# Adaptation products moved from TensorE to VectorE, attention jobs taken by head, masks written behind the scores

### Which function is being tuned?

```python
# first block, each layer
mod = c_act @ w_ada[l] + b_ada[l]           # c_act: (1, 1024); w_ada[l]: (1024, 6144)
shift1, scale1, gate1, shift2, scale2, gate2 = jnp.split(mod, 6, axis=-1)
o_mla = causal_softmax_attention(q_mla, k_mla, v_mla, mla_scale)   # 8 heads, 96 wide
o_sb = stick_breaking_attention(q_sb, k_sb, v_sb)                  # 8 heads, 64 wide
o_mb = moba_attention(q_mb, k_mb, v_mb)                            # 8 heads, 64 wide
# causal: sc = where(kpos <= qpos, q k^T * scale, -1e30); p = softmax(sc); o = p v

# second block, each layer: 4 query heads on 2 key heads, 64 wide
o_att = silu(z) * attention(q, [kc, k], [vc, v])     # tokens: 512 keys
oc_att = silu(zc) * attention(qc, kc, vc)            # context, first layer only: 256 keys
```

### What was edited?

Three things. The last eight units (group 2) of `w_ada` of layer 0, and of layer 1, are folded by VectorE at every second step from 18 on, where TensorE took them as row units at steps 18 to 27; each group gets one sum. A job of the second block is now one head with both halves of its 256 queries, where it was one half of the queries for two heads. And in MoBA and MLA the mask is added behind each score product, head by head, where all four masks were written first and the score products alternated between the two heads.

```diff
--- before.py
+++ after.py
@@ -72,14 +72,13 @@
 
 START_UNITS = [(0, "ada", n) for n in range(8)]
 L1 = N_CHUNKS
-TURNS = ([(at, (0, "ada", 8 + n), n % 3 if at < 10 else n % 2)
-          for n, at in enumerate((2, 2, 2, 6, 6, 6, 10, 10, 18, 18, 21, 21, 24, 24, 27, 27))] +
+TURNS = ([(at, (0, "ada", 8 + n), n % 3) for n, at in enumerate((2, 2, 2, 6, 6, 6, 10, 10))] +
          [(FF + at, (0, "mod2", n), n if at == 0 else 2) for n, at in enumerate((0, 0, 0, 4, 7, 10, 13, 16, 21, 24, 27))] +
-         [(L1, (0, "mod2", 11), 2)] +
-         [(L1 + at, (1, "ada", 16 + n), n % 2) for n, at in enumerate((18, 18, 21, 21, 24, 24, 27, 27))] +
-         [(L1 + FF, (1, "mod2", n), n) for n in range(3)] +
+         [(L1, (0, "mod2", 11), 2)] + [(L1 + FF, (1, "mod2", n), n) for n in range(3)] +
          [(L1 + FF + 4 + 4 * ((n + 1) // 2), (1, "mod2", 3 + n), n % 3) for n in range(9)])
-FOLDS = [(FF + 2 + 2 * n, (1, "ada", n), n % 2) for n in range(15)] + [(L1 + 2, (1, "ada", 15), 1)]
+FOLDS = ([(18 + 2 * n, (0, "ada", 16 + n), n % 2) for n in range(8)] +
+         [(FF + 2 + 2 * n, (1, "ada", n), n % 2) for n in range(15)] + [(L1 + 2, (1, "ada", 15), 1)] +
+         [(L1 + 18 + 2 * n, (1, "ada", 16 + n), n % 2) for n in range(8)])
 
 SUM_LAG = 3
 
@@ -882,8 +881,7 @@
             def by_half(bank):
                 return bank[:].rearrange("p (h t) -> p h t", h=NH)
 
-
-            jobs = [(s, p, i) for s in range(SEQ2) for p in range(2) for i in range(2)]
+            jobs = [(s, h) for s in range(SEQ2) for h in range(4)]
             job_step, job_lag = ([9 + 2 * n for n in range(8)], 2) if ctx_out else ([6, 8, 10, 12], 1)
 
             def job_stages(n):
@@ -932,9 +930,10 @@
 
                 name, e = key
                 if name == "att":
-                    s, p, i = jobs[e]
-                    c = slice(s * S + i * P, s * S + (i + 1) * P)
-                    return silu["za"][:, p, c], lambda part: results(2 + p, part)[:, c]
+                    s, h = jobs[e]
+                    r = slice(HD * (h % 2), HD * (h % 2) + HD)
+                    c = slice(s * S, (s + 1) * S)
+                    return silu["za"][r, h // 2, c], lambda part: results(2 + h // 2, part)[r, c]
                 gate_, first_ = {"pool_out": ("zp", 6), "fourier_out": ("zf", 0), "zc": ("zc", 4)}[name]
                 at = O_TILE[first_ + e * NH]
                 return silu[gate_][:, halves(e), 0:T], lambda part: (
@@ -1051,21 +1050,21 @@
                               stop=True).then_inc(ssq2_done.sem, 1)
 
                 def scores(n):
-                    s, p, i = jobs[n]
+                    s, h = jobs[n]
                     if n == 0:
                         reach(pe, qk_ready, len(groups))
                         reach(pe, k_moved, 2)
                         wait_evacuated2(pe, unit_no["v", 0])
-                    if n:
-                        reach(pe, prob2_ready, 2 * n)
-                    for e in range(2):
-                        r = slice(HD * e, HD * e + HD)
-                        keys = (qk[r, 2, :] if p == e else k_other[r, :])[:, s * S:2 * S]
-                        pe.matmul(s_bank[e][:, 0:2 * S - s * S], qk[r, p, s * S + i * P:s * S + (i + 1) * P], keys,
+                    r = slice(HD * (h % 2), HD * (h % 2) + HD)
+                    keys = (qk[r, 2, :] if h // 2 == h % 2 else k_other[r, :])[:, s * S:2 * S]
+                    for i in range(2):
+                        if n:
+                            reach(pe, prob2_ready, 2 * n - 1 + i)
+                        pe.matmul(s_bank[i][:, 0:2 * S - s * S], qk[r, h // 2, s * S + i * P:s * S + (i + 1) * P], keys,
                                   start=True, stop=True).then_inc(scores2_done.sem, 1)
 
                 def by_keys(n):
-                    s = jobs[n][0]
+                    s, h = jobs[n]
                     for i in range(2):
                         reach(pe, prob2_ready, 2 * n + i + 1)
                         if n:
@@ -1075,15 +1074,16 @@
                         last.then_inc(second2_done.sem, 1)
 
                 def values(n):
-                    s, p, _ = jobs[n]
+                    s, h = jobs[n]
                     if n:
                         reach(pe, o_read, n)
                     nk = 4 - 2 * s
-                    reach(pe, prob2_t_ready, 2 * n + 2)
-                    for t in range(nk):
-                        for e in range(2):
-                            last = pe.matmul(o_bank[HD * e:HD * e + HD, 0:P], v2[:, 2 * s + t, HD * p:HD * p + HD],
-                                             prob2_t[e][:, t * P:(t + 1) * P], start=t == 0, stop=t == nk - 1)
+                    for i in range(2):
+                        reach(pe, prob2_t_ready, 2 * n + i + 1)
+                        for t in range(nk):
+                            last = pe.matmul(o_bank[HD * (h % 2):HD * (h % 2) + HD, i * P:(i + 1) * P],
+                                             v2[:, 2 * s + t, HD * (h // 2):HD * (h // 2) + HD],
+                                             prob2_t[i][:, t * P:(t + 1) * P], start=t == 0, stop=t == nk - 1)
                     last.then_inc(values2_done.sem, 1)
 
                 def unit(n):
@@ -1454,9 +1454,11 @@
                     dve.tensor_tensor(place(1), part, place(0).bitcast(F32), ALU.subtract).then_inc(result_low.sem, 1)
 
                 def after_values(n):
+                    s, h = jobs[n]
                     part, _ = result_part(("att", n))
                     reach(dve, values2_done, n + 1)
-                    dve.tensor_tensor(part, part, o_bank[:, 0:P], ALU.mult).then_inc(result_ready.sem, 1)
+                    dve.tensor_tensor(part, part, o_bank[HD * (h % 2):HD * (h % 2) + HD, 0:S], ALU.mult).then_inc(
+                        result_ready.sem, 1)
                     reach(dve, result_ready, result_no["att", n] + 1)
                     dve.nop().then_inc(o_read.sem, 1)
                     low(("att", n))
@@ -1689,31 +1691,29 @@
                                 wait_evacuated(pe, RING[base + UKV] + e)
                             reach(pe, rope_done, rope_no[UKV - 1] + 1)
                             reach(pe, kpe_spread, 1)
-                    if branch != SB:
-
-
-                        for i in range(2):
-                            reach(pe, prob_ready, 2 * n - 1 + i)
-                            for at in (0, S):
-                                pe.matmul(s_bank[i][:, at:at + P], keep.ident_bf[:], keep.neg_bf[:], start=at == 0,
-                                          stop=False, skip_group_check=True)
-                        at = [(slice(64 * i, 64 * i + 64), pair) if branch == MB else (slice(0, QK), 2 * pair + i)
-                              for i in range(2)]
-                        heads = [(s_bank[i], q[r, t, :], kk[r, t, :]) for i, (r, t) in enumerate(at)]
-                        for s, qh, kh in heads:
-                            pe.matmul(s[:, 0:P], qh[:, 0:P], kh[:, 0:P], start=False, stop=True, skip_group_check=True)
-                        for s, qh, kh in heads:
-                            pe.matmul(s[:, P:P + S], qh[:, P:S], kh, start=False, stop=True,
-                                      skip_group_check=True).then_inc(scores_done.sem, 1)
-                        return
                     for i in range(2):
                         if n:
 
                             reach(pe, prob_ready, 2 * n - 1 + i)
-                        qh, kh = q[64 * i:64 * i + 64, pair, :], kk[64 * i:64 * i + 64, pair, :]
+                        if branch == MLA:
+                            qh, kh = q[0:QK, 2 * pair + i, :], kk[0:QK, 2 * pair + i, :]
+                        else:
+                            qh, kh = q[64 * i:64 * i + 64, pair, :], kk[64 * i:64 * i + 64, pair, :]
                         s = s_bank[i]
-                        pe.matmul(s[:, 0:S], kh[:, 0:P], qh, start=True, stop=True)
-                        last = pe.matmul(s[:, S:S + P], kh[:, P:S], qh[:, P:S], start=True, stop=True)
+                        if branch == SB:
+
+                            pe.matmul(s[:, 0:S], kh[:, 0:P], qh, start=True, stop=True)
+                            last = pe.matmul(s[:, S:S + P], kh[:, P:S], qh[:, P:S], start=True, stop=True)
+                        else:
+
+                            pe.matmul(s[:, 0:P], qh[:, 0:P], kh[:, 0:P], start=True, stop=False,
+                                      skip_group_check=True)
+                            pe.matmul(s[:, 0:P], keep.ident_bf[:], keep.neg_bf[:], start=False, stop=True,
+                                      skip_group_check=True)
+                            pe.matmul(s[:, P:P + S], qh[:, P:S], kh, start=True, stop=False,
+                                      skip_group_check=True)
+                            last = pe.matmul(s[:, S:S + P], keep.ident_bf[:], keep.neg_bf[:], start=False,
+                                             stop=True, skip_group_check=True)
```

### Where does the old version spend its time?

The page is one execution under the profiler, slowest core; times in us unless marked ns, Lnnn a source line. Parts: engine busy times, 40 slices in busy tenths (PEclk is TensorE's granted clock), DMA queues, the critical chain, the costliest instruction groups (busy, mean ns, idle before and its releaser), DMA issues.

```text
span 1526.9 us, 25376 instructions
## 1 busy us (share of the span) xinstructions
PE 1427.3 (93%) x10680; PEld 1288.0 (84%) x10680; DVE 824.6 (54%) x1256; ACT 756.1 (50%) x1229; POOL 174.4 (11%) x96
## 2 busy tenths in 40 slices
PE   5999889998999998998899989999999999999988
PEld 2888778998899998997798988999998777788878
DVE  3446755546666566467745566544463544318552
ACT  3465445654545444554465545544543445425462
POOL 0001110011000000001100110000002423134321
PEclk9999999999999999999999999999999999999989
DMA  8954456455778794641745455976442221122420
GB/s 312 361 179 154 136 188 217 149 187 166 248 281 305 271 329 169 223 139 53 263 166 180 152 192 192 331 232 208 164 149 69 71 83 58 54 91 83 137 84 29
DMA packets 196148, 269.31 MB, mean 176 GB/s; under 512 B 7101, under 2 KB 175810, under 8 KB 189762
## 3 DMA queue, kind: packets, MB, share of 16 engines
q1 hardware_dynamic: 196034, 267.68, 51.2%
HBM read 266.61 MB, written 1.05 MB: 175 GB/s over the span
## 4 chain that ended last, share of the span: by engine, by line
PE 75%; DVE 12%; ACT 6%; issue 2%; POOL 2%; SPq 1%; DMA 1%; DVEq 0%; ACTq 0%; POOLq 0%
PE first_dense L1620 12%; PE first_dense L1624 11%; PE first_dense L1622 11%; PE first_dense L995 5%; PE first_dense L997 5%; PE first_dense L998 5%; DVE first_w_lo L543 3%; PE first_misc L226 2%; PE first_s L1620 2%; PE first_s L1624 2%; PE first_s L1622 2%; PE first_dense L1785 2%; ACT first_w_hi L537 1%; PE first_o L1620 1%; PE first_t L1620 1%
## 5 line engine op out<-in xcount | busy, mean ns | idle before, releaser
L543 DVE TENSOR_TENSOR first_w_lo<-first_raw,first_w_hi 128x1024 fp32r<-128x1024 f32 (+2 forms) x308 | 370.4, 1210 | 328.5 <-ACT first_w_hi L537 326.9
L537 ACT ACTIVATE first_w_hi<-first_raw 128x1024 fp32r<-128x1024 f32 (+2 forms) x308 | 314.9, 1029 | 278.1 <-PE first_dense L1624 128.3
L1620 PE MATMUL first_dense<-first_h_parts,first_w_hi 128*128 128x256 f32 x1312 | 376.9, 287 | 10.4 <-DVE first_sq L2175 6.5
L1622 PE MATMUL first_dense<-first_h_parts,first_w_hi 128*128 128x256 f32 x1312 | 371.8, 283 | 0.0
L1624 PE MATMUL first_dense<-first_h_parts,first_w_lo 128*128 128x256 f32 x1312 | 371.8, 283 | 0.0
L1620 PEld LDWEIGHTS first_dense<-first_h_parts,first_w_hi 128*128 128x128 f32 x1312 | 251.8, 192 | 23.5 <-issue 13.6
L1622 PEld LDWEIGHTS first_dense<-first_h_parts,first_w_hi 128*128 128x128 f32 x1312 | 251.9, 192 | 0.3
L1624 PEld LDWEIGHTS first_dense<-first_h_parts,first_w_lo 128*128 128x128 f32 x1312 | 251.8, 192 | 0.0
L700 POOL TENSOR_TENSOR first_w_lo<-first_raw,first_w_hi 128x1024 fp32r<-128x1024 f32 x41 | 99.3, 2425 | 462.7 <-ACT first_w_hi L693 462.7
L997 PE MATMUL first_dense<-first_parts,first_w_hi 128*128 128x512 f32 (+1 forms) x384 | 132.5, 345 | 0.0
L995 PE MATMUL first_dense<-first_h_parts,first_w_hi 128*128 128x512 f32 (+1 forms) x320 | 114.0, 356 | 7.0 <-DVE first_sq L1484 3.5
(11 more groups left out here) (379 smaller groups left out, 2806.2 us busy)
## 6 DMA issues: line engine op xcount, KB each, us to landing
first_raw<-in_w_in SPq DMA_DIRECT2D x78, 1024.0 KB, 5.1
first_raw<-in_w_ff SPq DMA_DIRECT2D x64, 1024.0 KB, 6.0
first_units<-in_w_ada SPq DMA_DIRECT2D x41, 1024.0 KB, 5.9
first_raw<-in_w_out SPq DMA_DIRECT2D x16, 1024.0 KB, 5.0
first_mb<-in_w_mod SPq DMA_DIRECT2D x14, 1024.0 KB, 7.1
first_units<-in_w_mod SPq DMA_DIRECT2D x10, 1024.0 KB, 6.1
first_raw<-in_w_uq SPq DMA_DIRECT2D x8, 576.0 KB, 3.8
first_raw<-in_w_o_sb SPq DMA_DIRECT2D x4, 1024.0 KB, 4.9
```

The source lines that it names most:

```text
L537: act.activation(w_hi[g % SPLIT][:, c], raw[g % CHUNK_RING][:, c], ACT.Copy).then_inc(hi_made, 1)
L543: dve.tensor_tensor(w_lo[g % SPLIT][:, c], raw[g % CHUNK_RING][:, c], w_hi[g % SPLIT][:, c].bitcast(F32), ALU.subtract).then_inc(lo_made, 1)
L1620: pe.matmul(out, still[0](t), moving[0](t), start=start and t == n == 0, stop=False, skip_group_check=True)
L1622: pe.matmul(out, still[0](t), moving[1](t), start=False, stop=False, skip_group_check=True)
```

### How long did it take before?

| | before |
|---|---|
| median of three runs | 1528.71 us (1526.26 to 1529.13) |
| profiled execution, its own time | 1528.71 us |
| span of the profile | 1526.9 us |
| TensorE products (PE) busy | 1427.3 us, 93% |
| TensorE weight loads (PEld) busy | 1288.0 us, 84% |
| VectorE (DVE) busy | 824.6 us, 54% |
| ScalarE (ACT) busy | 756.1 us, 50% |
| GpSimd (POOL) busy | 174.4 us, 11% |
| chain that ended last | PE 75%, DVE 12%, ACT 6%, issue 2% |

### What was predicted before the run?

The prediction took TensorE to bound the kernel wherever the change acts. Its terms, -13 + 2 + 5 + 6.5 + 7 - 4 + 3 = +6.5 us, gave 1535 us, range 1525 to 1544 us.

### What happened to the run time?

New time over old: 1.0125, so slower.

The changed kernel took 1545.38 us, median of four runs (1542.26 to 1555.43), where the kernel before took 1528.59 us (1526.26 to 1529.13): a ratio of 1.0125, with a 95% interval of 1.0077 to 1.0172. It is slower by some 17 us; the forecast was 1535 us, in a range that ended at 1544.

What follows compares the result with a forecast made beforehand.

Steps and rivals of the forecast that it cites:

- fourteen units less on TensorE: In both layers' w_ada, sixteen row units leave TensorE and two sums enter, at 0.925 us each: -13.0 us.
- 2 us for the folds on VectorE: Sixteen folds of about 2.35 us each on VectorE, charged 2 us in all for low parts that come late.
- the folds sit where VectorE has room: Folds in the even steps, between stages of attention pairs; VectorE busy 17.86 of 32.00 us there; 2 us allowed.
- heads that no longer alternate: MoBA score products, one head after the other, lose overlap: 0.65 us on each of eight pairs, +5 us.
- weight loads behind masks: Masks between score products expose weight loads on TensorE: +3 us, as a guess.
- the 0.65 that the prediction priced for another reason: Per MoBA pair, overlap lost by taking heads in sequence: long products 0.43 us, short ones half of that.
- +6.5 us for scores: Second block, two 512-column score products from 1.06 to about 1.7 us; eight wide jobs, half on four narrow: +6.5 us.
- +7 us for values: Second block, a job's eight value products in one half of the columns, from 1.02 to 1.7 us: +7 us.
- 4 hidden: Second block: TensorE already idles 8.5 us before the transposes, so about 4 us of the loss is hidden.
- The other outcome that the prediction named: Softmax waits hide most of the second block's loss, masks cost nothing: -4 us, 1525 us; chance of faster 0.18.

### Why was the prediction wrong?

The changed kernel is 17 us slower, and the loss has three parts. Timed each by itself, the attention jobs by head cost 8.1 us, the folds of the sixteen moved units on VectorE 4.4 us and the masks behind the scores 3.4 us; their sum, 15.9 us or 1.04%, lies within the 0.77 to 1.72% measured for all three together. The prediction gave these parts +9.5, -11 and +8 us. So it had the direction, but +6.5 us for the size, because one term had the wrong sign.

**The step that failed: fourteen units less on TensorE, priced at -13 us, and 2 us for the folds on VectorE.** The moves were to bring 11 us; with only the sixteen units moved, and jobs and masks as before, the kernel took 1532.06 us against 1527.76, +4.4 us, 15 us away from the term. The prediction held that TensorE bounds the kernel wherever the change acts, and read that from a stretch, 230 to 262 us, in which TensorE was busy all the time. But the moved units don't all stand there: in each layer the first four run ahead of a wait of 5.7 us, in which TensorE stands until VectorE's rotations and low parts, and ScalarE behind them, are through. With three of those four cut to 8 columns, in both layers, the kernel took 1527.75 us against 1527.24: up to 5.5 us of TensorE work gone, nothing gained, as busy time and idle time in the attention stage of layer 1 changed by -2.2 and +2.2 us.

**That the folds sit where VectorE has room fell as well.** The prediction put them into the even steps, between the stages of the attention pairs, because VectorE was busy for 17.86 of 32 us. That share said nothing of the moments at which TensorE waits for VectorE. With only the folds moved, TensorE's busy time in the attention stage of layer 1 fell by 4.9 us, its idle time grew by 6.8 us, and the granted clock went from 0.97 to 0.95. The seven units that TensorE does less there were worth 6.5 us at the prediction's price; part of the difference went to the clock: behind a new wait of 3.11 us for a low part TensorE worked at 0.50 from 755 to 758 us. Folds of 1.28, 2.26, 2.26 and 3.30 us stood on the chain of waits in layer 0. My own next explanation, that the first two are the cost, since they delay the wait of 5.7 us, was not borne out: with the folds at steps 22 to 33, where they stood at 18 to 32, the kernel still took 1530.63 us, +2.7 us, and TensorE's idle time in that stage was still 24.4 us against 18.0 before. So the added VectorE work came back as waits at both places where it was tried; how much each single fold costs stays open.

**The masks behind the scores: the effect was there, its mechanism and its size were misjudged.** The prediction charged +5 us for heads that no longer alternate and +3 us, as a guess, for weight loads behind masks. The order by itself cost nothing: the kernel took 1527.63 us with the products taken head by head and the masks ahead, and a MoBA pair 1.25 us against 1.24. With the masks between the products a pair took 2.78 us. In MLA, whose products have 96 rows (the prediction calls them full-height), the same masks cost 0.12 us a pair (1.75 to 1.87 us). What sets the two apart is the height: MoBA's 64-row products and the 128-row masks alternate, with seven changes of height inside a pair where there was one. The Trainium skill says in "TensorEngine Tiling (Array Packing)", under Key Properties, that changing the tiling mode, and not just the tile, drains TensorE; the 2.78 us beside 1.25 agree with it. Not all of the 1.54 us need be that. Before, a MoBA pair was 0.51 us shorter than an MLA pair of the same columns, as its two heads use different halves of the rows; the masks between may well end this overlap. By this estimate about 0.5 us of the 1.54 are lost overlap, near the 0.65 that the prediction priced for another reason, and about 0.9 the changes of height; no run separates them.

Eight MoBA pairs at 1.54 us make 12.3 us, but with only the masked scores changed the kernel lost 3.4 us (1.2 to 5.5): three of the four pairs of a layer stand ahead of the same wait for VectorE and ScalarE, which shrank from 5.7 to 1.9 us in each layer, 7.6 us together. In the whole change, with the folds as well, that wait did not shrink: it was 8.5 us in layer 0 and 8.4 in layer 1, where the folds alone gave 6.7 and 7.3. So that the three parts add up is an agreement within the wide interval of the whole, and what each costs beside the others is not shown.

**The jobs by head: right in mechanism, a little high, and near in part by luck.** The forecast was +6.5 us for scores and +7 us for values with 4 hidden, 9.5 us; with only the jobs changed the kernel took 1536.3 us, +8.1 us (5.8 to 10.4). Score products of a job with 512 keys went from 1.06 to 1.91 us and its value products from 1.02 to 1.89, since the products of a job now lie in the same half of TensorE's rows or columns. The Trainium skill says in "TensorEngine Tiling (Array Packing)", under Key Properties, that different tiles can work in parallel; the trace agrees: two products in different halves took 1.06 us and two in the same half 1.91. More was lost than forecast (TensorE's busy time +14.3 us, not 13.5) and more was hidden, 6.0 us and not 4: two waits for the softmax and the activations shrank from 8.5 to 5.5 and from 3.5 to 0.5 us.

**The other outcome that the prediction named**, a kernel at 1525 us because waits hide most of the second block's loss and the masks are free, needed the 13 us of the moved units, of which nothing came out.

### What carries over to other kernels?

Before pricing work that is moved off a busy engine, look in the trace for that engine's next wait behind the work and ask what ends it: where another engine's work ends it, the wait can grow by what the move saves. A stretch without waits is not typical of the others. The engine that takes the work is judged in the same way, by whether another engine waits on it in that stage, not by its busy share. In the attention, products of one partial height are best kept together: it was the full-height product between them, not their order, that cost time.

### What did the runs show of the hardware?

Two products of 64 rows and 128 columns, and two of 256, took as long head by head as in turns (1.25 and 1.24 us), with nothing of another height between them. Four full-height products of 128 bf16 columns stand ahead of them in both and are part of these times; put between them, they brought the same work to 2.78 us. Between products of 96 rows they cost only 0.12 us more than ahead of them.

The granted clock fell in more places than behind long waits. Behind the wait of 8.47 us TensorE worked at 0.55 for about 4 us, and behind the 5.7 us of the kernel before at 0.52 for 4 us, so in layer 0 the longer wait had no longer slow stretch behind it; behind 1.9 us the clock stayed at 1.00. In both kernels with masks between the 64-row products it fell to 0.50 at the end of the first MoBA pair of a layer, or right behind it, with TensorE busy all the time (from 182 to 185 us in layer 0 and 735 to 737 us in layer 1 of the changed kernel); the six kernels with the masks ahead show 1.00 behind that pair. In the attention stage of layer 1 the mean granted clock was 0.97 before, 0.95 with the folds alone and 0.94 after the whole change.
